# Decoder step on eight cores: the nearest attention group in residue order, the last token tile in two pieces, the scheduler's prices changed

**Trace summary.** One profiled execution on the slowest core, in us unless ns is written; L12 is line 12 of the kernel. 1 busy time (PEld: TensorE's weight loads), 2 busy tenths in 40 slices (PEclk: granted clock), 3 DMA queues, 4 the chain that ended last, 5 costly groups with the idle time before them and its releaser, 6 DMA issues.

```text
span 1775.7 us, 37028 instructions; the slowest of 8 cores (1771.4 to 1775.7 us)
## 1 busy us (share of the span) xinstructions
PE 1738.3 (98%) x13809; PEld 1183.4 (67%) x13809; DVE 860.5 (48%) x1798; ACT 681.2 (38%) x1384; POOL 118.1 (7%) x225
## 2 busy tenths in 40 slices
PE   6999999999999999999999999999999999999997
PEld 4666666666677666676667666666666666666665
DVE  4667752222466655656646544764572223522225
ACT  5222331111266667676667522432242111311112
POOL 1000200000110000000000000000000000000000
PEclk9999999999999999999999999999999999999999
DMA  7845655457754552541732874585556574675732
GB/s 168 191 82 101 130 110 107 82 108 144 163 112 104 113 113 56 123 96 56 142 89 74 201 150 91 129 180 128 103 100 120 105 142 94 151 151 98 138 62 95
DMA packets 61950, 208.79 MB, mean 118 GB/s; under 512 B 7760, under 2 KB 29776, under 8 KB 59856
## 3 DMA queue, kind: packets, MB, share of 16 engines
q0 software_dynamic: 27792, 113.26, 38.6%
q1 hardware_dynamic: 33840, 93.14, 17.6%
q10 hardware_dynamic: 144, 0.03, 0.0%
HBM read 289.42 MB, written 74.22 MB: 205 GB/s over the span
## 4 chain that ended last, share of the span: by engine, by line
PE 90%; DVE 5%; issue 2%; ACT 2%; DMA 1%; DVEq 0%; ACTq 0%; SPq 0%; POOLq 0%
PE ps L704 90%; DVE xr L723 2%; DVE ht L727 1%; DMA xr<-x_in 1%; DVE fw L723 1%; ACT fw L708 0%; ACT xr L708 0%; DMA wr<-w_gu 0%; DVE fw L1331 0%; DVE xr L727 0%; ACT fw L710 0%; DVE S L1381 0%; DVE xr L717 0%; PE ps L1348 0%; ACT fw L1329 0%
## 5 line engine op out<-in xcount | busy, mean ns | idle before, releaser
L704 PE MATMUL ps<-ht,wr 128*128 128x342 bf16 (+7 forms) x6912 | 1140.7, 312 | 6.0 <-ACT ht L840 2.9
L704 PEld LDWEIGHTS ps<-ht,wr 128*128 128x128 bf16 x6912 | 659.7, 98 | 341.3 <-issue 9.7
L704 PE MATMUL ps<-ar,wr 128*128 128x342 bf16 (+2 forms) x2652 | 406.6, 308 | 0.7 <-DVE fw L723 0.7
L708 ACT ACTIVATE fw<-ps 128x342 f32<-128x342 f32 (+3 forms) x406 | 193.4, 479 | 540.7 <-PE ps L704 535.2
L704 PEld LDWEIGHTS ps<-ar,wr 128*128 128x128 bf16 x2652 | 258.8, 98 | 126.7 <-issue 1.0
L723 DVE TENSOR_TENSOR ar<-ps,fw 128x342 bf16<-128x342 f32 (+3 forms) x222 | 117.1, 532 | 328.5 <-PE ps L704 321.7
L723 DVE TENSOR_TENSOR fw<-ps,fw 128x342 f32<-128x342 f32 (+2 forms) x276 | 140.3, 513 | 154.4 <-PE ps L704 142.7
L704 PE MATMUL ps<-wr,ht 128*128 128x128 bf16 (+1 forms) x2080 | 195.9, 221 | 0.7 <-issue 0.7
L732 ACT ACTIVATE fw<-xr 128x342 f32<-128x342 f32 (+4 forms) x171 | 81.4, 487 | 272.8 <-DVE xr L727 230.7
L704 PEld LDWEIGHTS ps<-wr,ht 128*128 128x128 bf16 (+1 forms) x2080 | 154.3, 114 | 26.3 <-issue 3.7
L723 DVE TENSOR_TENSOR fw<-fw 128x342 f32<-128x342 f32 (+5 forms) x231 | 123.6, 542 | 60.4 <-ACT fw L732 53.6
(11 more groups left out here) (117 smaller groups left out, 808.8 us busy)
## 6 DMA issues: line engine op xcount, KB each, us to landing
wr<-w_gu POOLq DMA_DIRECT2D x87, 512.0 KB, 5.5
wr<-w_dn POOLq DMA_DIRECT2D x30, 704.0 KB, 6.5
wr<-w_mg POOLq DMA_DIRECT2D x16, 768.0 KB, 8.0
wr<-w_qkv POOLq DMA_DIRECT2D x12, 768.0 KB, 11.2
wr<-w_mg POOLq DMA_DIRECT2D x16, 384.0 KB, 8.2
xd_scratch<-xr SPq DMA_DIRECT2D x32, 171.0 KB, 4.5
xr<-xd_scratch SPq DMA_DIRECT2D x4, 1368.0 KB, 13.5
y_out<-xr SPq DMA_DIRECT2D x16, 342.0 KB, 4.7
```

Of the source, the lines that this page charges most:

```text
L704: P.op(PE, lambda e: e.matmul(o(), lhsT=l(), rhs=r(), start=start, stop=stop, skip_group_check=True), reads=rd, writes=wr)
L708: P.op(ACT, lambda e: e.activation(out=o(), in_=i(), func=func, scale=scale), reads=rd, writes=wr, lead=lead)
```

**Old kernel.**

| what | us |
|---|---|
| median of 3 runs | 1779.99 |
| the runs | 1822.51, 1779.99, 1778.88 |
| the profiled execution | 1777.2 |
| its slowest core, first to last instruction | 1775.7 |
| TensorE busy in it | 1738.3 |
| VectorE busy in it | 860.5 |
| ScalarE busy in it | 681.2 |

**Computes.**

```python
ATT_GROUPS = ((128, 1), (512, 4), (2048, 16))   # (window, dilation); 4 heads x 128 each
# query t reads t, t-d, ..., t-window; the groups' outputs are merged per head,
# with weights proportional to their softmax denominators:
for g, (win, dil) in enumerate(ATT_GROUPS):
    o, s = dilated_group_prompt(qa[:, :, g], ka[:, :, g], va[:, :, g], win, dil)
att = combine_groups(outs, lses)
# HGRN2: S_t = diag(f_t) S_{t-1} + k_t v_t^T, in chunks of 64; then cross attention to 256 memory tokens
xp = xp + merge_branches(att, head_rmsnorm(o_hg, g_hg_out[l]), o_mem, zg, *bw)
xp = xp + 0.5 * half_ffn(xp, *ffn2)
y_prompt = rmsnorm(xp, g_final)
```

**Patch.**

1. `op_cost`: DVE copies and `tensor_scalar` from SBUF to SBUF are priced at 0.52 ns per element; single operations get an added price (`xtra`): reordering copies from SBUF 380 ns (ACT) or 90 (DVE), the addition of `P16` 610, the multiplication by `ebv` 265.
2. Attention: the queries of the dilation-1 group are stored in 4 residues (as those of the dilation-4 group already were), scores and `num` are laid out with the residue outermost. Matmuls of the dilation-4 group now write 128 neighbouring columns, those of the dilation-1 group four runs of 32, those of the dilation-16 group every fourth column. The dilation-1 and -4 sums are joined by an addition with runs of 32; `P16` is added last, still with a long stride. Masks are kept once (128 columns) and read repeatedly. The final product writes tokens in order and reads `num` and the reciprocals with a stride of 128.
3. End: tile 5 is done as 216 and then 128 tokens. For the last 128, x is scaled by the gain on ACT as each block is ready, the last square goes straight to the matmul with ones, and two products of 512 columns are stored from a buffer of their own, into a new output `y_end`.

```diff
-            p.occ = 75 + p.n * (0.52 if p.bf else 1.04)
+            p.occ = 75 + p.n * (0.52 if p.bf or p.one else 1.04)
...
+        for e in (xtra or {}):
+            if e in costs:
+                costs[e].occ += xtra[e]
...
         si, ti = tiles[2]
+        n1 = TW[ti] - NE                      # NE = 128
...
+        c0, n, dd = parts[0]
+        ss = SumSq(n)
         for dp in range(8):
-            pb = down_one(wbs[dp], dp, si, ti, TOFF[ti] - HOFF[half], dact, sss[ti], False)
+            pb = end_down(wbs[dp], dp, si, ti, c0, n, dd, ss.add, dact, half)
             if pb is not None:
-                finish(ti, pb)
+                end_finish(ti, c0, n, dd, pb)
+        c0, n, dd = parts[1]
...
+        for dp in range(8):
+            if dp < 7:
+                p7 = end_down(wbs[dp], dp, si, ti, c0, n, dd, lambda x, d, last, dp=dp: ss.add_to(pb, x, d, dp == 6, True, False), dact, half)
+            else:
+                end_down(wbs[dp], dp, si, ti, c0, n, dd, lambda x, d, last: ss.sq_to(pb, x, d, False, True), dact, half)
...
+            P.flex({ACT: lambda e, v=v, g=g: e.activation(out=v(), in_=v(), func=AF.Copy, scale=g)}, reads=[dd[dp], dvec], writes=[dd[dp]])
+        end_last(ti, c0, n, dd, pb)
...
+    def end_last(ti, c0, n, dd, pb):
+        rs = rstd(pb, n, 1024.0, [])
...
+        for q in range(2):
...
+            tt(lambda q=q: yv[:, q * 4 * n:(q + 1) * 4 * n].rearrange("p (c n) -> p c n", c=4), lambda q=q: x3[:, 4 * q:4 * q + 4, c0:c0 + n],
+               lambda: rs.t[:, 0:n].unsqueeze(1).to_broadcast([128, 4, n]), ALU.mult, dd[4 * q:4 * q + 4] + [rs.d], [dq])
+            P.dma(SP, lambda e, q=q: e.dma_start(out=y_end[:, q * 4 * n:(q + 1) * 4 * n], in_=yv[:, q * 4 * n:(q + 1) * 4 * n]),
...
     def qk_proj(s, g, kind, wv, wd, zs, dst, tiles=QT):
         win, dil = WIN[g]
-        L = T // dil
+        if g == 0 and kind == 0:
+            dil = 4
...
     def att_range(s, R, q4, k4, v4, q1, k1, v1, v16, P16):
...
-        tt(lambda: ns.t, lambda: o1.t, lambda: b1.t, ALU.add, [o1.d, b1.d], [ns.d], engs=(DVE,))
-        tt(nsn, nsn, v16n, ALU.add, [ns.d] + P16.ds, [ns.d], engs=(DVE,))
...
+        tt(lambda: n2.t, lambda: o1.t, lambda: b1.t, ALU.add, [o1.d, b1.d], [n2.d], engs=(DVE,))
         if R:
-            tt(lambda: n2.t, lambda: o4.t, lambda: b4.t, ALU.add, [o4.d, b4.d], [n2.d], engs=(DVE,))
-            tt(n4, n4, lambda: nat4(n2.t), ALU.add, [ns.d, n2.d], [ns.d], engs=(DVE,))
+            tt(lambda: ns.t, lambda: o4.t, lambda: b4.t, ALU.add, [o4.d, b4.d], [ns.d], engs=(DVE,))
+            tt(lambda: rju(ns.t), lambda: rju(ns.t), lambda: jru(n2.t), ALU.add, [ns.d, n2.d], [ns.d], engs=(DVE,))
         else:
-            tt(n4, n4, lambda: nat4(o4.t), ALU.add, [ns.d, o4.d], [ns.d], engs=(DVE,))
+            tt(lambda: rju(ns.t), lambda: rju(o4.t), lambda: jru(n2.t), ALU.add, [o4.d, n2.d], [ns.d], engs=(DVE,))
+        tt(lambda: ria(ns.t), lambda: ria(ns.t), lambda: P16.t.rearrange("p (a r l) -> p r l a", a=4, r=4)[:, :, 32 * R:32 * R + 32, :],
+           ALU.add, [ns.d] + P16.ds, [ns.d], engs=(DVE,), xtra={DVE: 610.0})
...
-            mm(lambda j=j: num.t[:, j * 128:(j + 1) * 128], ...
+            mm(lambda j=j: num.t[:, :].rearrange("p (r l) -> p r l", r=4)[:, :, 32 * j:32 * j + 32], ...
...
-            mm(lambda r=r: num.t[:, r:512:16], ...
+            mm(lambda r=r: num.t[:, (r % 4) * 128 + r // 4:(r % 4) * 128 + r // 4 + 125:4], ...
...
-            mm(lambda r=r: num.t[:, r:512:4], ...
+            mm(lambda r=r: num.t[:, r * 128:(r + 1) * 128], ...
...
-        tt(lambda: br(0, s, R * 512, 512), lambda: num.t[:, :], lambda: rc.t[:, :], ALU.mult, [num.d, rc.d], [dbrs(0, s, R * 512)])
+        tt(lambda: ir(br(0, s, R * 512, 512)), lambda: ri(num.t[:, :]), lambda: ri(rc.t[:, :]), ALU.mult, [num.d, rc.d], [dbrs(0, s, R * 512)])
```

More of the change, by code:

```diff
@@ L89, in __init__ @@
         self.bf = False
+        self.one = False
         self.ap = False
@@ L114, in call @@
                 self.bf = all(x.dtype == BF16 for x in aps)
+                self.one = name in ("tensor_copy", "tensor_scalar") and all(str(x.space) != "PSUM" for x in aps)
             return self
@@ L598 @@
 RAW = (0, 1, 2)
+NE = 128
 def build_nc():
@@ L710, in actf, with evac @@
             P.op(ACT, lambda e: e.activation(out=o(), in_=i(), func=func, scale=scale, bias=bias), reads=rd, writes=wr, lead=lead)
-    def evac(o, i, rd, wr, engs=(ACT, DVE)):
+    def evac(o, i, rd, wr, engs=(ACT, DVE), xtra=None):
         alts = {}
@@ L812, in add, with sq_to, add_to @@
             return None
+        def sq_to(self, pb, src, dsrc, start, stop):
+            n = self.n
+            q = fw.new()
+            v = lambda: q.t[:, 0:256].bitcast(BF16)[:, 0:n]
+            square(v, lambda: src, [dsrc], [q.d], self.engs)
+            mm(lambda: pb.t[:, 0:n], lambda: ones_b[:, :], v, start, stop, [q.d, dob], [pb.d])
+        def add_to(self, pb, src, dsrc, last, start, stop):
+            n = self.n
+            q = fw.new()
+            square(lambda: q.t[:, 0:n], lambda: src, [dsrc], [q.d], self.engs)
+            if self.acc is None:
+                self.acc = q
+                return
+            a = self.acc
+            if not last:
+                tt(lambda: a.t[:, 0:n], lambda: a.t[:, 0:n], lambda: q.t[:, 0:n], ALU.add, [q.d, a.d], [a.d], engs=(DVE,))
+                return
+            ob = fw.new()
+            v = lambda: ob.t[:, 0:256].bitcast(BF16)[:, 0:n]
+            tt(v, lambda: a.t[:, 0:n], lambda: q.t[:, 0:n], ALU.add, [a.d, q.d], [ob.d])
+            mm(lambda: pb.t[:, 0:n], lambda: ones_b[:, :], v, start, stop, [ob.d, dob], [pb.d])
     def hslice(ti):
@@ L1009, in masks @@
         P.op(POOL, lambda e: e.memset(t.t[0:64, 320:384], 0.0), writes=[t.d])
[L1010 to L1011 removed]
+        P.op(POOL, lambda e: e.tensor_copy(out=m_hg[:, :], in_=t.t[:, 256:384]), reads=[t.d], writes=[dmh])
+        r4 = lambda a: a.rearrange("p (u r) -> p r u", r=4)
+        c4 = lambda a: a.rearrange("p (r u) -> p r u", r=4)
+        P.op(POOL, lambda e: e.tensor_copy(out=c4(m_own1[:, :]), in_=r4(t.t[:, 0:128])), reads=[t.d], writes=[dmo])
+        P.op(POOL, lambda e: e.tensor_copy(out=c4(m_back1[:, :]), in_=r4(t.t[:, 128:256])), reads=[t.d], writes=[dmb])
         u = fw.new()
@@ new lines, in last_down, with end_down, end_finish @@
+        end_last(ti, c0, n, dd, pb)
+    def end_down(wb, dp, si, ti, c0, n, dd, add, dact, half):
+        pd = down_mm(wb, si, ti, TOFF[ti] - HOFF[half] + c0, dact, n)
+        xv = lambda: xc(ti, dp)[:, c0:c0 + n]
+        stt(xv, lambda: pd.t[:, 0:n], 0.5, xv, ALU.mult, ALU.add, [pd.d, dd[dp]], [dd[dp]])
+        return add(xv(), dd[dp], dp == 7)
+    def end_finish(ti, c0, n, dd, pb):
+        rs = rstd(pb, n, 1024.0, [])
+        for c in range(8):
+            xv = lambda c=c: xc(ti, c)[:, c0:c0 + n]
+            stt(xv, xv, gfi[:, c:c + 1], lambda: rs.t[:, 0:n], ALU.mult, ALU.mult, [dd[c], rs.d, dvec], [dd[c]])
+        x3 = xr[:, ti * XW:ti * XW + 8 * TW[ti]].rearrange("p (c n) -> p c n", c=8)
+        y3 = y_out[ti, :, 0:8 * TW[ti]].rearrange("p (c n) -> p c n", c=8)
+        for q in range(2):
+            do = Dep()
+            P.dma(SP, lambda e, q=q: e.dma_start(out=y3[:, 4 * q:4 * q + 4, c0:c0 + n], in_=x3[:, 4 * q:4 * q + 4, c0:c0 + n]),
+                  reads=dd[4 * q:4 * q + 4], writes=[do], lane="out")
+            outs.append(do)
```

93 lines of the change are left out of this document (64 added, 29 removed).

**Predicted.** TensorE was taken to bound the kernel, busy 1738.3 of 1775.7 us. Terms of -5.4, -7.5, -3.0 and -1 sum to -16.9, giving 1760.3 to 1763.1 and a forecast of 1762 us, range 1752 to 1773.

**Effect.** New time over old: 0.9936, so faster.

The changed kernel takes 1767.48 us (median of 4 runs, 1765.84 to 1767.82), the kernel before 1778.88 beside it: 0.9936 of it, 95% interval 0.9916 to 0.9955, 11.4 us less. All medians and ratios in this document leave out executions in which the cores of a die show a lower granted clock and take longer (here one of before's four, 1822.51 us). 1762 was forecast, 1752 to 1773 the range. The profiled execution took 1765.84 us.

A forecast was written before the change was run, and what follows sets the result against it.

The forecast's parts named there:

- the second rival: Mixer: the waits move, so half or all of the waits' gain is lost; 1766 to 1771 us, chance 0.17.
- its signs: Idle time before the 512-column matmul with ones stays 4 us or more, or the same time stands before score matmuls.
- A: Mixer matmuls: 112 dilation-4 matmuls write neighbouring columns, 104 to 56 ns each, 5.4 us less; runs of 32 taken at nothing.
- the first rival: Mixer matmuls: runs of 32 columns cost like single columns; 1768 us, or 1774 if query reads slow too; chance 0.12.
- B: Mixer: waits for the denominators' matmul with ones shrink by shorter addition chains and a later place; -7.5 us, bounds 0 to -8.5.
- C: The end after the last product: split last tile and fewer, smaller steps; -3.0 us, bounds -4.1 to -1.0.
- D: Rest of the mixer: new prices reorder the plan and idle time falls; -1 us, bounds -5.8 to +8.5.
- The bound of +8.5: Mixer: worst case of the reordering, which could open as much waiting as the denominators' waits cost, 8.5 us.
- The cover of the final product: Mixer, DVE: the strided final product, 0.685 us before, 16 times, hides since DVE idles 41%; taken at nothing.
- the third rival: Final product on DVE, strided reads: 1.71 us each, total 1786; slower than before from 1.34 us per product; chance 0.02.
- The sum: Whole kernel: -5.4 - 7.5 - 3.0 - 1 = -16.9 us against before.

The follow-up runs named there:

- layout_only: The kernel before with only the change's attention layout, without the new prices and the new end; 1771.46 us, 0.9968 of before.
- prices_again: The kernel before, its layout and end kept, with the new prices and 0.61 us added to the price of both strided additions; 1771.76 us, 0.9968 of before.
- after_again: The changed kernel run once more, nothing altered; 1768.73 us, 0.9948 of before.
- bulk_late_cs: The changed kernel with the mixer's 1 MB cache copies put behind the mixer and the `cs_att` load planned 4 us later; 1764.76 us, 0.9926 of before.
- bulk_late: The changed kernel with only the mixer's 1 MB cache copies put behind the mixer; 1766.38 us, 0.9932 of before.
- bulk_out: The changed kernel with the mixer's 14 cache copies of 1 MB spread over the feed-forwards; 1773.06 us, 0.9973 of before.
- bulk_out_b: The kernel before with the mixer's 14 cache copies of 1 MB moved to the feed-forwards; 1788.05 us, 1.0056 of before.
- cs_late: The changed kernel with the scheduler told that the `cs_att` load lands 4 us later; 1769.32 us, 0.9954 of before.

**Why the prediction was right, and which step failed.**

1767.48 lies in the stated range, 5.5 us above the forecast, and half a microsecond above the narrower range of 1757 to 1767 that came from the terms themselves. By its number it falls to the second rival (1766 to 1771); by its signs it does not, as the idle time before the matmul with ones is gone.

- **A, 5.4 us for the contiguous writes: right.** 112 x (103 - 56) = 5.3 us, and runs of 32 columns cost as neighbours do, for writes and reads; the first rival fell. Of the two sentences of the Trainium skill (Advanced Engine Details and Errata, section Memory Cachelines, PSUM Cachelines) the one that anything not contiguous slows matmuls would have cost 6 us here; the trace goes with the other, on two neighbouring elements.
- **B, 7.5 us for the waits: right in size, its reason only half.** The row fell by 7.0 us of 7.1. I gave the shorter chain (0.63 us) and the later place (0.61) equal parts. The joining addition takes 0.42, as taken. But layout_only has the shorter chain and keeps 5.4 of the 7.2 us of waits; prices_again has the old chain and keeps 1.4. The place in the list did most of it.
- **C, 3.0 us for the end: right, a little small.** 3.4 to 4.0 in the profiles, 3.2 (1.2 to 5.0) alone. No update came late; the half microsecond that I held back for that was not used. 6.3 us remain after the last product, 6.6 were worked out.
- **D, -1 us for the plan elsewhere: wrong.** This is the step that failed, by size and in its argument ("a price nearer to what the chip takes moves a consumer to where its data is"). On the two best cores the mixer gained 12.1 and 12.5 us, where A and B (7.0 and some 1.5 of overlap) make 13.8: D is +1 to +2 there, and these two also have short pauses and a wait for `cs_att`. In after_again the two cores without a pause gained 13.1 and 13.6, so without the new waits D is near nothing. On the slowest three another 5 to 7 us were lost. The kinds of loss were not on my list: waits for blocks of code, and half clock after pauses. The bound of +8.5 held them by its width, not by its reason, and that the whole time stayed in the range is in that part luck.
- **The cover of the final product held**: 1.04 us, under the 1.34 from which the third rival decides; 0 to 2 us of it show. The estimate of 0.98 from the Trainium skill (Vector Engine (DVE) Microarchitecture Reference, section 5.2) agrees with it to 0.06.
- The sum was -16.9. Core 0's 16.7 comes to nearly the same, but by chance: its mixer gained 1.4 us less than A, B and D say, and what follows 1.0 more than C. The metric is the slowest core, and the four whose clock fell in the mixer (1, 3, 4 and 6) gained 5 to 9 us less than the sum.

What stays open: why the change, with the same copies at the same places, has longer pauses than before (prices_again has them, layout_only shorter ones), which other transfers hold up a block when the copies are away (bulk_late_cs), and why the clock falls for 3.41 us after one pause, for 13.65 after another and after a third not at all. That the clock's share is 2 to 5 us on a core of the change is read from its rows; it was not taken away by itself.

**What to carry to other kernels.**

Read the gain on every core, not on the slowest alone: here the terms of the mixer nearly held on two cores, and the difference to the others named the new cost. When small waits vanish, look next at what shared supplies (code, loads) the faster stretch asks for, and at which transfers one could move out of it. A price that tells a scheduler that a sum is slow can be worth more than making the sum faster: here it ended 5.8 of 7.2 us of waits, the faster sum alone 1.8. And before a row is read, count its records: on a core that lacks some, a wait stands before the wrong matmul.

**What the runs showed of the hardware.**

- TensorE can wait for its own code: pauses of 0.2 to 6.0 us in stretches of short matmuls, at instructions a multiple of 256 apart, each ending some 1.4 us after a 16 KB block has landed; different from run to run and core to core. With the 1 MB copies out of the stretch they were at most 0.2 and 0.3 us in two kernels (bulk_late, bulk_out), but 1.3 in bulk_late_cs and 1.0 in bulk_out_b.
- A single pause can be followed by 3.4 to 13.7 us at a granted clock of 0.50 (1.2 GHz): in the change after 1.3 to 2.1 us, though others of up to 1.5 us in the same profile were not. In cs_late it also followed two shorter waits, one soon after the other (0.79 and 0.58 us on core 2, 0.79 and 0.75 on core 5). Before, with waits of up to 1.1 us, no clock fell in the mixer.
- A matmul that writes or reads runs of 32 columns takes 56 ns from start to start, as a contiguous one; every fourth column 103 to 109.
- A wait that is already met is not free on TensorE: 128 of them, added in its first 20 us, stand some 0.1 us apart in the trace and put the start of the mixer off by about 6 us, some 50 ns each.
